# Gated linear attention in a hybrid decoder layer: how the decayed keys are formed, and the place of a decode product

**Profiler page.** One profiled execution on the slowest core, in us unless ns is written; L12 is line 12 of the kernel. 1 busy time (PEld: TensorE's weight loads), 2 busy tenths in 40 slices (PEclk: granted clock), 3 DMA queues, 4 the chain that ended last, 5 costly groups with the idle time before them and its releaser, 6 DMA issues.

```text
span 1769.5 us, 28924 instructions; the slowest of 8 cores (1748.9 to 1769.5 us)
## 1 busy us (share of the span) xinstructions
PE 1514.2 (86%) x9296; PEld 863.1 (49%) x9296; DVE 1017.3 (57%) x1628; ACT 811.0 (46%) x1833; POOL 341.8 (19%) x294
## 2 busy tenths in 40 slices
PE   2877728778878498888887999999899999999997
PEld 1533315555555345555554555555555554554543
DVE  3775755666766445655556323333457665665668
ACT  4577625555565366666656423333442231230235
POOL 0010114444444201122113022112200000100000
PEclk9899968987999688888889999999999999999999
DMA  8400022012000701113214922112591513312314
GB/s 206 97 1 1 1 40 38 25 32 55 25 26 25 122 17 48 49 49 81 63 48 75 201 59 68 49 39 79 124 261 15 70 19 43 48 23 39 42 23 192
DMA packets 94256, 111.24 MB, mean 63 GB/s; under 512 B 6354, under 2 KB 77522, under 8 KB 94042
## 3 DMA queue, kind: packets, MB, share of 16 engines
q0 software_dynamic: 44768, 37.28, 14.8%
q1 hardware_dynamic: 47528, 71.27, 13.1%
q10 hardware_dynamic: 1816, 0.85, 0.2%
HBM read 115.62 MB, written 31.04 MB: 83 GB/s over the span
## 4 chain that ended last, share of the span: by engine, by line
PE 54%; DVE 5%; ACT 3%; issue 3%; DVEq 0%; DMA 0%; POOL 0%; ACTq 0%; POOLq 0%; SPq 0%
PE pb L114 53%; DVE onb L131 1%; PE pb L117 1%; ACT fE L120 1%; DVE gtmp L123 1%; DVE gat L123 1%; ACT L120 1%; DVE Sb L131 0%; DVE kt L123 0%; DVE cvf L131 0%; ACT eE L120 0%; ACT jk L120 0%; ACT eB L120 0%; DVE obT L123 0%; DVE xr L123 0%
## 5 line engine op out<-in xcount | busy, mean ns | idle before, releaser
L114 PE MATMUL pb<-hT,wsl 128*128 128x416 bf16 x2240 | 408.4, 345 | 23.3 <-ACT pre L120 23.3
L114 PEld LDWEIGHTS pb<-hT,wsl 128*128 128x128 bf16 x2240 | 221.0, 99 | 206.9 <-issue 39.6
L120 ACT ACTIVATE preF<-pb 128x416 f32<-128x416 f32 x110 | 56.5, 521 | 277.5 <-PE pb L114 277.5
L114 PE MATMUL pb<-wsl,aT 128*128 128x512 bf16 (+1 forms) x748 | 164.4, 381 | 0.6 <-DVE aT L123 0.6
L123 DVE TENSOR_TENSOR x<-x,pb 128x512 f32<-128x512 f32 (+1 forms) x136 | 93.4, 687 | 56.7 <-PE pb L114 55.3
L114 PEld LDWEIGHTS pb<-wsl,aT 128*128 128x128 bf16 (+1 forms) x748 | 72.5, 98 | 91.5 <-issue 6.8
L123 DVE TENSOR_TENSOR aT<-gu,pb 128x416 bf16<-128x416 bf16 x110 | 62.0, 586 | 89.4 <-PE pb L114 51.0
L131 DVE SCALAR_TENSOR_TENSOR cvf<-preF,pw,cvf 128x2064 f32<-128x2064 f32 x44 | 104.2, 2369 | 4.6
L1532 POOL TENSOR_TENSOR Sgn<-Sgn,gtmp 128x1024 f32<-128x1024 f32 x16 | 37.9, 2366 | 276.8 <-DVE gtmp L123 276.8
L131 DVE SCALAR_TENSOR_TENSOR cv<-pre,pq,cv 128x2064 f32<-128x2064 f32 x36 | 85.3, 2368 | 3.8
L2036 POOL TENSOR_TENSOR obT<-sA,sB 128x416 bf16<-128x416 f32 x32 | 47.7, 1490 | 179.1 <-DVE sB L123 179.1
(11 more groups left out here) (310 smaller groups left out, 2921.4 us busy)
## 6 DMA issues: line engine op xcount, KB each, us to landing
wsl<-w_ffn_in POOLq DMA_DIRECT2D x22, 512.0 KB, 7.8
x1d<-xr SPq DMA_DIRECT2D x20, 416.0 KB
xst<-xp SPq DMA_DIRECT2D x16, 512.0 KB, 6.8
Sg<-sg SPq DMA_DIRECT2D x16, 512.0 KB, 4.7
ng_s<-Sgn SPq DMA_DIRECT2D x16, 512.0 KB, 3.2
x<-x1d SPq DMA_DIRECT2D x16, 512.0 KB, 14.6
y_p<-preF SPq DMA_DIRECT2D x15, 512.0 KB, 2.6
xr<-xp SPq DMA_DIRECT2D x18, 416.0 KB
```

What stands on the lines that cost most here:

```text
L114: return pe.matmul(out, lhsT=lhsT, rhs=rhs, start=first, stop=last)
L120: return act.activation(out=out, in_=in_, func=func, **kw)
```

**Starting point.**

- runs: 1768.56, 1769.49, 1938.46 us
- the profiled execution, its own time: 1771.04 us
- its span (slowest core): 1769.5 us
- TensorE busy: 1514.2 us (86%)
- VectorE busy: 1017.3 us (57%)
- ScalarE busy: 811.0 us (46%)
- GpSimd busy: 341.8 us (19%)
- first and last start of the `eE` exponential, 17 tiles: 628.8 and 943.6 us

**Computes.**

```python
def _gla_chunk_step(S, inp):
    q, k, v, lg = inp
    Bc = jnp.cumsum(lg, axis=-2)
    ...
    o = (jnp.einsum('bhcd,bhde->bhce', q * jnp.exp(Bc), S)
         + jnp.einsum('bhij,bhje->bhie', attn, v))
    bl = Bc[:, :, -1]
    S = (S * jnp.exp(bl)[..., None]
         + jnp.einsum('bhcd,bhce->bhde', k * jnp.exp(bl[:, :, None] - Bc), v))
    return S, o

def _gla_recurrent(q, k, v, lg, s0):
    def step(S, inp):
        qt, kt, vt, lt = inp
        S = S * jnp.exp(lt)[..., None] + jnp.einsum('bhk,bhv->bhkv', kt, vt)
        return S, jnp.einsum('bhk,bhkv->bhv', qt, S)
```

**Modification.** The suffix sums and `eE` are dropped. ScalarE copies the last column of the prefix sums (`blast`), forms `exp(blast - prefix)` for each head in channel layout (`eS`), and VectorE multiplies the keys by it before the transposition (`khT`). TensorE transposes the product later in the step, and ScalarE copies it to `khat`. The wait for the decode copy moves from the sums to the transposes. VectorE forms the first `gtmp` ahead of the scaled outputs `onb`, and the transposes of `onb` and their copy go behind the third gate unit.

```diff
--- before.py
+++ after.py
@@ -1412,7 +1412,7 @@
         sb.top = m_wb
         wv = [wv0, wv1]
         ltok = [sb("ltok%d" % i, [128, 512], F32) for i in range(2)]
-        eE = sb("eE", [128, 512], F32)
+        eS = sb("eS", [128, 4, 128], F32)
         eB, eNB = sb("eB", [128, 4, 128], F32), sb("eNB", [128, 4, 128], F32)
         kt = sb("kt", [128, 4, 128], BF16)
         khat = [sb("khat%d" % i, [128, 512], BF16) for i in range(2)]
@@ -1436,6 +1436,7 @@
         gsc = sb("gsc", [128, 2, 16], F32)
         gdec = sb("gdec", [128, 64], F32)
         gq = sb("gq", [128, 4, 16], F32)
+        khT, blast = sb("khT", [128, 4, 128], BF16), sb("blast", [128, 4], F32)
         odecb, gfin = sb("odecb", [128, 8, 16], F32), sb("gfin", [128, 2, 128], F32)
 
         sb.top = m_top - 8192
@@ -1445,7 +1446,7 @@
         wb, wgb = sb("wb", [128, 8, 1024], BF16), sb("wgb", [128, 8, 1024], BF16)
         ld_wa, ld_wga, ld_wb, ld_wgb = (sem(x) for x in "ld_wa ld_wga ld_wb ld_wgb".split())
         b_zero, b_pd, b_ad, b_dd = (sem(x) for x in "b_zero b_pd b_ad b_dd".split())
-        b_z, b_ez, b_lt, b_sf, b_eE, b_eB, b_kh, b_qt, b_at, b_atm = (sem(x) for x in "b_z b_ez b_lt b_sf b_eE b_eB b_kh b_qt b_at b_atm".split())
+        b_z, b_ez, b_lt, b_sf, b_bl, b_eS, b_eB, b_khT, b_kT, b_kh, b_qt, b_at, b_atm = (sem(x) for x in "b_z b_ez b_lt b_sf b_bl b_eS b_eB b_khT b_kT b_kh b_qt b_at b_atm".split())
         b_o, b_kv, b_S, b_Sbb, b_ss, b_ol, b_or, b_on, b_ot, b_oT = (sem(x) for x in "b_o b_kv b_S b_Sbb b_ss b_ol b_or b_on b_ot b_oT".split())
         ld_G, st_G = [sem("ld_G%d" % i) for i in range(2)], [sem("st_G%d" % i) for i in range(2)]
         b_vb, b_tm, b_Sg, b_Sn, b_qs, b_od, b_gq, b_fi, b_pf = (sem(x) for x in "b_vb b_tm b_Sg b_Sn b_qs b_od b_gq b_fi b_pf".split())
@@ -1535,24 +1536,27 @@
         def pe_z(t):
             c0, n = TILES[t]
             if t:
-                pe.wait_ge(b_eE, t - 1)
                 pe.wait_ge(b_ez, t)
             mm(PB[0][0:n, 0:512], lrbT[0:17, c0:c0 + n], wgk[0:17, :]).then_inc(b_z, 1)
 
         def pe_sums(t):
-            c0, n = TILES[t]
+            n = TILES[t][1]
             lt = ltok[t % 2]
             pe.wait_ge(b_lt, t + 1)
             if t:
                 pe.wait_ge(b_atm, t)
+            for h in range(4):
+                i = mm(heads(2)[:, h, 0:n], lt[0:n, h * 128:(h + 1) * 128], cn["c_tris"][0:n, 0:n])
+            i.then_inc(b_sf, 1)
+
+        def pe_khT(t):
+            n = TILES[t][1]
+            pe.wait_ge(b_khT, t + 1)
             if t >= 3:
                 pe.wait_ge(b_od, t - 2)
-            mm(PB[0][0:n, 0:512], cn["c_trisuf"][0:n, 0:n], lt[0:n, :])
-            for h in range(4):
-                tr(pbf(1)[0:n, h * 128:(h + 1) * 128], obT[:, 4 + h, c0:c0 + n], ident_b[:, :])
-            for h in range(4):
-                i = mm(heads(2)[:, h, 0:n], lt[0:n, h * 128:(h + 1) * 128], cn["c_tris"][0:n, 0:n])
-            i.then_inc(b_sf, 1)
+            for h in range(4):
+                i = tr(pbf(1)[0:n, h * 128:(h + 1) * 128], khT[:, h, 0:n], ident_b[:, :])
+            i.then_inc(b_kT, 1)
 
         def pe_attn(t):
             n = TILES[t][1]
@@ -1662,8 +1666,6 @@
                     pe_fill(("v", 17, 1))
                     continue
                 if prep:
-                    if Q == 0:
-                        pe.wait_ge(b_ad, 1)
                     pe_sums(Q)
                     pe_fill(("v", Q, 0))
                 if rec:
@@ -1672,8 +1674,11 @@
                 pe_gate(step, 0)
                 if rec:
                     pe_khv(R, 1)
+                if prep:
+                    if Q == 0:
+                        pe.wait_ge(b_ad, 1)
+                    pe_khT(Q)
                 if first:
-                    pe.wait_ge(b_eE, Q + 1)
                     pe_z(F)
                 if prep:
                     pe_fill(("v", Q, 1))
@@ -1683,9 +1688,9 @@
                 pe_gate(step, 1)
                 if dec:
                     pe_decv(b, 1)
+                pe_gate(step, 2)
                 if rec:
                     pe_oTb(R)
-                pe_gate(step, 2)
                 if dec:
                     pe_decq(b)
             pe.wait_ge(b_fi, 1)
@@ -1718,14 +1723,26 @@
             n = TILES[t][1]
             act.wait_ge(b_sf, t + 1)
             if t:
-                act.wait_ge(b_kh, t)
+                act.wait_ge(b_khT, t)
                 act.wait_ge(b_qt, t)
+                act.wait_ge(b_eS, t)
             if t > 1:
                 act.wait_ge(b_S, 2 * (t - 1))
-            af(eE[0:n, :], PB[0][0:n, 0:512], AF.Exp).then_inc(b_eE, 1)
+            af(blast[:, :], heads(2)[:, :, n - 1], AF.Copy).then_inc(b_bl, 1)
             af(eB[:, :, 0:n], heads(2)[:, :, 0:n], AF.Exp, bias=eps_col[:, 1:2])
             af(eNB[:, :, 0:n], heads(2)[:, :, 0:n], AF.Exp, scale=-1.0)
             af(colb[t % 2][:, :], heads(2)[:, :, n - 1], AF.Exp).then_inc(b_eB, 1)
+            act.wait_ge(b_bl, t + 1)
+            for h in range(4):
+                i = af(eS[:, h, 0:n], heads(2)[:, h, 0:n], AF.Exp, scale=-1.0, bias=blast[:, h:h + 1])
+            i.then_inc(b_eS, 1)
+
+        def act_khat(t):
+            n = TILES[t][1]
+            act.wait_ge(b_kT, t + 1)
+            if t > 1:
+                act.wait_ge(b_kv, 2 * (t - 1))
+            af(khat[t % 2][0:n, :], pbf(1)[0:n, 0:512], AF.Copy).then_inc(b_kh, 1)
 
         def act_Sbb(t):
             act.wait_ge(b_S, 2 * t + 2)
@@ -1802,14 +1819,16 @@
                 if rec:
                     act_norm_ob(R)
                 act_gate_at(step, 0)
+                if prep:
+                    act_khat(Q)
                 if first:
                     act_lt(F)
                 if rec:
                     act_Sbb(R)
                 act_gate_at(step, 1)
+                act_gate_at(step, 2)
                 if rec:
                     act_oTb(R)
-                act_gate_at(step, 2)
                 if dec:
                     act_decq(b)
             act.wait_ge(b_pf, 2)
@@ -1830,12 +1849,12 @@
                 i = stt(Sb[:, h, :], Sb[:, h, :], colb[t % 2][:, h:h + 1], PB[6][:, (h % 2) * 256:(h % 2) * 256 + 256], ALU.mult, ALU.add)
             i.then_inc(b_S, 1)
 
-        def dve_khat(t):
-            n = TILES[t][1]
-            dve.wait_ge(b_eE, t + 1)
-            if t > 1:
-                dve.wait_ge(b_kv, 2 * (t - 1))
-            tt(khat[t % 2][0:n, :], pbf(1)[0:n, 0:512], eE[0:n, :], ALU.mult).then_inc(b_kh, 1)
+        def dve_khT(t):
+            c0, n = TILES[t]
+            dve.wait_ge(b_eS, t + 1)
+            if t:
+                dve.wait_ge(b_kT, t)
+            tt(khT[:, :, 0:n], obT[:, 4:8, c0:c0 + n], eS[:, :, 0:n], ALU.mult).then_inc(b_khT, 1)
 
         def dve_qt(t):
             c0, n = TILES[t]
@@ -1914,8 +1933,8 @@
                     dve_v(17)
                     continue
                 if prep:
-                    dve_khat(Q)
                     dve_qt(Q)
+                    dve_khT(Q)
                 if rec:
                     dve_S_b(R, 0)
                     dve_S_b(R, 1)
@@ -1923,10 +1942,10 @@
                 if prep:
                     dve_v(Q)
                     dve_gat(Q)
+                if dec:
+                    dve_decv(b, 0)
                 if rec:
                     dve_onb(R)
-                if dec:
-                    dve_decv(b, 0)
                 dve_gate_at(step, 1)
                 if dec:
                     dve_decv(b, 1)
```

More of the change, by code:

```diff
@@ L1547, in pe_sums @@
                 pe.wait_ge(b_atm, t)
-            if t >= 3:
-                pe.wait_ge(b_od, t - 2)
-            mm(PB[0][0:n, 0:512], cn["c_trisuf"][0:n, 0:n], lt[0:n, :])
-            for h in range(4):
-                tr(pbf(1)[0:n, h * 128:(h + 1) * 128], obT[:, 4 + h, c0:c0 + n], ident_b[:, :])
             for h in range(4):
@@ L1555, in pe_sums @@
             i.then_inc(b_sf, 1)
+        def pe_khT(t):
+            n = TILES[t][1]
+            pe.wait_ge(b_khT, t + 1)
+            if t >= 3:
+                pe.wait_ge(b_od, t - 2)
+            for h in range(4):
+                i = tr(pbf(1)[0:n, h * 128:(h + 1) * 128], khT[:, h, 0:n], ident_b[:, :])
+            i.then_inc(b_kT, 1)
         def pe_attn(t):
```

**Estimate beforehand.** TensorE was taken to bound the linear-attention stage, busy 281.4 of 317 us. Per step 1.2 + 0.45 + 0.6 - 0.5 = 1.75 us, over 16 steps 28 us, gave 1741 us, range 1727 to 1757.

**After the run.** Run time went down by 1.6%.

The changed kernel took 1740.82 us (1736.89 to 1745.52) against 1769.09 us before: a ratio of 0.9841, with a 95% interval of 0.9817 to 0.9865, or 28 us. Ratios and times here are of undisturbed runs. The prediction said 1741 us. On the mean of the eight cores the profiled spans went from 1759.3 to 1731.3 us.

The account below looks back on a forecast made before the run.

Parts of the forecast that it names:

- The suffix-sum product: TensorE, linear-attention stage: removing this product saves 1.2 us a step, taken as the mean of both clocks.
- The wait for the decode copy: TensorE's wait for ScalarE's decode copy, 7.1 us in all, goes, since only the transposes still wait: 0.45 us a step.
- The wait for the product `gtmp`: TensorE's 24.3 us wait before the second decode broadcast goes, but the decode query product then waits: 0.6 us a step gained.
- The later state update: VectorE's new product delays the state update; the second half of the key-value product waits 0.5 us longer a step.
- ScalarE's longer chain: Sums to first decode broadcast outlasts TensorE's work ahead: 3 us wait a step, 20 us net cost, 1790 us; no separate chance.
- ScalarE's slack: ScalarE's added exponentials and copies, about 1.4 us more a step, fill most of its slack without making it the bound.

**Why the prediction was right in its sum and wrong in one step.**

What bounds the stage was right: TensorE, with the other engines' added work hidden. The measured cause of the 28 us is that TensorE has about 14 us less work, the suffix-sum product, and 17 us less waiting (the wait for the decode copy and a part of that for `gtmp`), while 3 to 4 us were lost again to a lower clock. The two parts of the change did not do this side by side. Changing the keys alone, in the old order, took 1727.5 us, 42 us under the kernel before (ratio 0.9762, 0.9722 to 0.9802), and over half of it was clock: of the 39 us by which the stage became shorter, 22 us were time lost to the clock, 15 us work and 2 us waiting. The new order gave a part of it back: with it the kernel took 1738.2 to 1740.8 us. This is the stage of 16 steps, from the first to the last start of the `eB` exponential, on the mean of the cores, in us. "Work" is an estimate: busy time times the granted clock, that is, what TensorE's work would take at full clock; "lost" is the rest of its busy time.

| kernel | length | idle | clock | work | lost to the clock |
|---|---|---|---|---|---|
| before | 308.5 | 36.6 | 0.90 | 245 | 27 |
| new order alone | 307.9 | 24.5 | 0.86 | 245 | 39 |
| one wait moved off the sums | 294.6 | 29.7 | 0.92 | 244 | 21 |
| new keys alone | 269.5 | 34.5 | 0.98 | 230 | 5 |
| both (the change) | 281.5 | 19.8 | 0.89 | 232 | 30 |
| both, suffix-sum product put back | 289.0 | 21.8 | 0.92 | 247 | 20 |
| the change, its wait filled with useless products | 260.5 | 13.7 | 0.99 | 245 | 2 |

- **The suffix-sum product, forecast at 1.2 us a step, 19 us.** Right in kind, somewhat too large. TensorE's work fell by 13 to 15 us (245 to 230 or 232). The same product put back into the changed kernel, its result unread, cost 12 to 15 us, with the clock up from 0.89 to 0.92. The forecast's 1.2 us was called the mean of 0.93 us at full clock and twice that, which would be 1.4; 0.93 us over 16 steps is 15 us, which is what the runs show.
- **The wait for the decode copy, forecast at 7 us.** Right for the wait itself: with that wait alone taken off the sums of the old kernel, the idle time fell by 6.9 us. But the kernel became 13 us faster (ratio 0.9925, 0.9902 to 0.9947), as the clock rose with it from 0.90 to 0.92. The forecast had no term for that.
- **The wait for the product `gtmp`, forecast as 0.6 us a step gained, 10 us.** This is the step that failed. The waits moved as said: in front of the second broadcast 24.3 became 3.9 us, and the query product waited 14.4 us. Less waiting was taken for less time, at an unchanged clock. The new order alone took 12 us of idle time out of the stage and moved the kernel by nothing (ratio 1.0004, 0.9977 to 1.0032); on top of the new keys it took 15 us of idle time out and made the kernel 11 to 13 us slower. What it saved in waiting TensorE lost to the clock, 12 us in the one case and 25 us in the other.
- **The later state update, forecast as 0.5 us a step lost.** It is there where the clock is full: with the new keys alone the second half of the key-value product waited 7.9 us between 640 and 880 us on core 1, against 1.5 us before, some 0.4 us more in a step. In the whole change it was 1.7 us, and 8.1 us in the same kernel with its wait filled and the clock at 0.99. So at half clock the slower sums and value product in front of it gave VectorE the time.
- **ScalarE's longer chain, named as the way to a slowdown.** The slowdown did not come: the short exponentials took 19.4 us of ScalarE's time and the key copy 9.8 us, and TensorE waited 1.3 us for that copy in all. The added work was also said to fill most of ScalarE's slack, and it did not: ScalarE was busy 196.8 us of the stage before and 213.2 of 281.5 us after, which leaves 68 us idle. Its busy time rose by 1.0 us a step; the forecast said 1.4, where the durations it named give 1.5.

That the sum came out so close was luck, since errors cancelled: the forecast had 19 us of work and 9 us of waiting; measured were about 14 us of work and 17 us of waiting, and 3 to 4 us went to the clock. The clock itself looks untouched, 0.90 and 0.89, only because the new keys raised it and the new order lowered it.

Why the clock falls in the changed kernel: in the step read closely, the granted clock was 1.00 until the end of the 0.9 us wait and 0.50 from within the query product behind it, and stayed there through the sums and most of the value product. Nearly every step had such a fall, 1 to 3 us behind the start of the query product. That the waiting in this place is the cause was shown by filling it. Four useless products of 512 columns, about 1.0 us, in place of the wait, brought the clock of the stage from 0.89 to 0.99 and the kernel from 1738.2 to about 1718 us: faster by 20 us with more work. Moving the wait did it too. With VectorE's order put back, TensorE waited 1.72 us in front of the broadcast, then ran a gate unit, and the kernel took 1730.5 us; with TensorE's and ScalarE's order put back it waited 1.30 us in front of the transposes of the scaled outputs, a gate unit again followed, and it took 1721.5 us. The Trainium skill, in "TensorE: Matmul & The Clock Gate", section "Part 1: The HAM clock gate", says that "the default state is throttled, and activity releases the throttle". These runs agree in direction: 0.50 behind wait and query product, 1.00 when the wait was filled.

Still open are two things. What part the query product has in the falls is not shown, as no run made it wider or moved it away. And a gate unit behind a wait did not keep the clock up in every kernel. Read in slices of 0.25 us between 640 and 880 us on all eight cores, the clock fell 59 times in the kernel before. Of these falls 26 came behind the query product and the wait for the decode copy, and with that wait moved away they were gone. The other 33 came behind a wait of 1.7 to 1.9 us in front of the broadcast or of the transposes, with a gate unit following, and made over three quarters of the time at half clock. With the new keys and the old order TensorE still waited 1.7 us in front of that broadcast, and there were 16 falls of any kind. Why this wait cost the clock with the old keys and hardly with the new ones, and so most of the rise from 0.90 to 0.98, no run shows.

**What to carry to other kernels.**

Where TensorE is the bound, read the granted clock beside the idle time, cut at the events of one step: a microsecond of waiting can cost far more or far less than itself, by what stands next to it. Try moving a wait away from a group of tiny products, with a block of wide ones between them, and where a wait can't be moved, try filling it with useless wide products. Measure the clock afterwards: the first of the two kept it up with the new keys but not in the kernel before. And when a change has two parts, time each alone: here the better part alone was 11 to 13 us faster than both together.

**What the runs showed of the hardware.**

- In the changed kernel the granted clock fell from 1.00 to 0.50 behind only 0.9 us of idle TensorE, followed directly by sixteen one-column products (1.8 us). A wait of 1.7 us followed by a gate unit left it at 1.00 with the new keys alone, but in the kernel before it fell to 0.50 within that gate unit and stayed there for some 10 us. The Trainium skill, in "TensorE: Matmul & The Clock Gate", section "HAM oscillation — how this bites in real kernels", describes falls behind waits for transfers that come back with every tile. Here waits of 0.9 and 1.7 us for VectorE did it, in a stage in which TensorE was busy 88% (before) and 93% (changed) of the time.
- This program gained by useless work: 14 groups of four products of 512 columns, 20 us (1.2%).
- An exponential of 128x128 in fp32 took 397 ns on the mean on ScalarE in this stage, against 596 ns for 128x512 before: four short ones cost 19.4 us over the stage where one long one had cost 10.1 us.
